# A slot table made by small matrix products, and a third expert product taken one block late, in a hybrid decoder layer

**Profile.** One profiled execution on the slowest core, in us unless ns is written; L12 is line 12 of the kernel. 1 busy time (PEld: TensorE's weight loads), 2 busy tenths in 40 slices (PEclk: granted clock), 3 DMA queues, 4 the chain that ended last, 5 costly groups with the idle time before them and its releaser, 6 DMA issues.

```text
span 1570.4 us, 21143 instructions
## 1 busy us (share of the span) xinstructions
PE 1397.3 (89%) x8197; PEld 1186.2 (76%) x8198; DVE 753.8 (48%) x839; ACT 637.9 (41%) x955; POOL 230.2 (15%) x302
## 2 busy tenths in 40 slices
PE   5999999899898879999998898937699999999980
PEld 4789998789744439999885598826588888888870
DVE  6554408511255543248004322777175444885557
ACT  6222324210266652036114311425164445775553
POOL 2000021000044420000000000437111111121110
PEclk7999999999999999999999899957899999999995
DMA  4111100211000041134010020376496665897678
GB/s 143 55 54 54 55 1 1 68 40 54 1 1 1 1 161 55 58 104 135 28 54 3 0 68 28 128 274 193 156 357 234 224 220 221 330 399 269 245 292 321
DMA packets 96137, 199.60 MB, mean 127 GB/s; under 512 B 4924, under 2 KB 39928, under 8 KB 96072
## 3 DMA queue, kind: packets, MB, share of 16 engines
q1 hardware_dynamic: 87784, 171.53, 30.6%
q0 software_dynamic: 8288, 27.17, 4.8%
HBM read 173.46 MB, written 25.22 MB: 127 GB/s over the span
## 4 chain that ended last, share of the span: by engine, by line
PE 78%; DVE 8%; issue 5%; ACT 4%; POOL 3%; DMA 2%; SPq 0%; POOLq 0%; DVEq 0%; ACTq 0%
PE psum L1546 14%; PE psum L1547 14%; PE psum L1548 14%; PE psum L1871 8%; PE psum L1864 5%; PE psum L1863 5%; PE psum L1862 5%; PE psum L1797 2%; PE psum L1728 2%; POOL slot_table L630 1%; PE psum L1845 1%; PE psum L1729 1%; PE psum L1533 1%; ACT work L888 1%; PE psum L1889 1%
## 5 line engine op out<-in xcount | busy, mean ns | idle before, releaser
L1546 PE MATMUL psum<-w_split,act_split 128*128 128x256 f32 x896 | 256.5, 286 | 10.8 <-DVE act_split L1276 5.0
L1547 PE MATMUL psum<-w_split,act_split 128*128 128x256 f32 x896 | 255.4, 285 | 0.0
L1548 PE MATMUL psum<-w_split,act_split 128*128 128x256 f32 x896 | 255.4, 285 | 0.0
L1862 PE MATMUL psum<-act_split,xT_split 128*128 128x256 f32 (+1 forms) x576 | 184.1, 320 | 2.6 <-DVE xT_split L1460 2.6
L1863 PE MATMUL psum<-act_split,xT_split 128*128 128x256 f32 (+1 forms) x576 | 183.9, 319 | 0.0
L1864 PE MATMUL psum<-act_split,xT_split 128*128 128x256 f32 (+1 forms) x576 | 183.8, 319 | 0.0
L1546 PEld LDWEIGHTS psum<-w_split,act_split 128*128 128x128 f32 x896 | 173.9, 194 | 12.8 <-DVE act_split L1276 5.9
L1547 PEld LDWEIGHTS psum<-w_split,act_split 128*128 128x128 f32 x896 | 173.9, 194 | 0.1
L1548 PEld LDWEIGHTS psum<-w_split,act_split 128*128 128x128 f32 x896 | 173.7, 194 | 0.0
L1546 PE MATMUL psum<-act_split,w_split 128*128 128x512 f32 x384 | 151.5, 395 | 9.3 <-DVE w_split L1017 9.3
L1547 PE MATMUL psum<-act_split,w_split 128*128 128x512 f32 x384 | 151.2, 394 | 0.0
(11 more groups left out here) (305 smaller groups left out, 2389.8 us busy)
## 6 DMA issues: line engine op xcount, KB each, us to landing
expert_raw_b<-in_w_e SPq DMA_DIRECT2D x64, 1024.0 KB, 8.4
expert_raw_a<-in_w_e SPq DMA_DIRECT2D x32, 1024.0 KB, 5.4
arena<-in_w_in SPq DMA_DIRECT2D x14, 1024.0 KB, 5.3
arena<-in_x SPq DMA_DIRECT2D x16, 512.0 KB, 6.8
arena<-expert_rows SPq DMA_DIRECT2D x16, 512.0 KB, 9.4
arena<-in_w_out SPq DMA_DIRECT2D x4, 1024.0 KB, 4.9
arena<-in_w_mk SPq DMA_DIRECT2D x4, 1024.0 KB, 4.8
arena<-in_w_mv SPq DMA_DIRECT2D x4, 1024.0 KB, 4.8
```

Source lines behind the costliest of these rows:

```text
L1546: te.matmul(o, lhs(0, k), rhs(0, k), start=(k == 0), stop=False)
L1547: te.matmul(o, lhs(0, k), rhs(1, k), start=False, stop=False)
L1548: last = te.matmul(o, lhs(1, k), rhs(0, k), start=False, stop=(k == n - 1))
L1862: te.matmul(o, xTs[0][:, k, :], w[0][:, k, cols], start=(k == 0), stop=False)
```

**Old kernel.**

| What | us |
|---|---|
| median of three runs | 1575.7 |
| the profiled execution's own time | 1572.12 |
| its span in the trace | 1570.4 |
| TensorE busy | 1397.3 (89%) |
| VectorE busy | 753.8 (48%) |
| ScalarE busy | 637.9 (41%) |
| GpSimd busy | 230.2 (15%) |
| TensorE busy in the stretch 1150 to 1500 us | 350.0 of 350 |
| the same in 1500 to 1545 us, and in 1545 to 1571 us | 26.0 and 0.0 |
| from the first gather's issue to the last third product's end | 1062.5 to 1526.0 |
| start of the last two third products (24 matmuls each) | 1502.45 and 1520.52 |
| one VectorE split of half a w1 matrix, mean | 2.29 |
| two ScalarE splits of half a w1 matrix | 3.71 |

**Computes.**

```python
SEQ, D_MODEL, D_EXPERT, N_GROUPS, EXP_PER_GROUP, TOP_K = 1024, 1024, 512, 4, 4, 2   # float32
x = x + parallel_mixer(rmsnorm(x), ...)      # mLSTM and stick-breaking attention
x = x + memory_attention(rmsnorm(x), rmsnorm(mem), ...)
h = rmsnorm(x, ln_ffn)
x = x + hier_moe(h, ...)
return rmsnorm(x, ln_final)

def hier_moe(h, ...):
    p_g = softmax(t @ w_rg + b_rg)                      # 4 groups, the best one is taken
    e_logits = (t @ w_re + b_re).reshape(n_tok, 4, 4)   # the best two experts in that group
    top_w, top_i = top_k(softmax(e_sel), 2); top_w = top_w / sum(top_w)
    gate = onehot_g * (p_sel * e_gate)
    for g in range(N_GROUPS):
        a = einsum('nd,edf->nef', t, w_e1[g])
        u = einsum('nd,edf->nef', t, w_e3[g])
        y = y + einsum('nef,efd->nd', silu(a) * u * gate[:, g, :, None], w_e2[g])
    return y
```

**Modification.**

- The slot table: each slot is split into a place (0 to 127) and a block. For every pair there is a one-hot row over places and a one-hot row over blocks multiplied by the destination; sixteen small matmuls add them up to the whole table in PSUM, and sixteen more give a table of gates. Nothing of it goes through DRAM.
- The third product of a block runs in the next block, after that one's two input products; w2 is split again in every block. The second input product fills one PSUM bank with 512 columns instead of two with 256.
- The eviction of the third product multiplies by the gate of each slot, and an indirect DMA with an add sends its rows to the residual rows in DRAM, instead of a plain one to a buffer of their own. The gather of three blocks on is issued ahead of that DMA. Padding slots add zeros to 128 spare rows.
- The tail loads 8 tiles of residual rows, and norms and stores them.
- The first two splits of w1 go from GpSimd to VectorE.

```diff
     h_d = nc.dram_tensor("normed_rows", (SEQ, D), F32).ap()
-    slot_d = nc.dram_tensor("slot_table", (SLOTS, 2), I32).ap()
-    y_d = nc.dram_tensor("expert_rows", (2 * SEQ + SLOTS, D), F32).ap()
-    x1_d = nc.dram_tensor("x1_rows", (SEQ, D), F32).ap().rearrange("(t p) d -> t p d", p=P)
+    sum_d = nc.dram_tensor("summed_rows", (SEQ + P, D), F32).ap()
+    x1_d = sum_d.rearrange("(t p) d -> t p d", p=P)
...
             with sp.Fori(0, E - 1) as e:
-                for q in range(NQ):
-                    sp.wait_ge(e_lo, e * NQ + q + 1)
+                for q in range(4):
+                    sp.wait_ge(e_lo, e * 4 + q + 1)
+                    load_piece(e + 1, q)
+                for q in range(4, NQ):
+                    sp.wait_ge(w2_kept, e * 2 + q - 3)
                     load_piece(e + 1, q)
...
-            sp.wait_ge(e_lo, E * NQ)
+            sp.wait_ge(w2_kept, 2 * E)
+            tot = sp.value_load(cum_i[0:1, E - 1:E], min_val=E, max_val=MAXB)
+            sp.wait_ge(y_stored, (tot + 2) * 16)
+            sp.wait_ge(xb_in, (tot + 2) * 16)
             for i in range(NT):
                 sp.dma_start(x1[:, i, :], x1_d[i]).then_inc(x_in[i], 16)
-            sp.wait_ge(table_set, 16 * 2 * NT)
-            tot = sp.value_load(cum_i[0:1, E - 1:E], min_val=1, max_val=MAXB)
-            sp.wait_ge(y_stored, tot * 16)
-            for i in range(NT):
-                for c in range(2):
-                    at = c * SEQ + i * P
-                    sp.dma_start(yg_t[i][c], y_d[at:at + P, :]).then_inc(yg_in[i], 16)
...
+            pool.wait_ge(table_made, 2)
+            gather_tokens(slot_of[:, 0, 0:1])
+            pool.wait_ge(xt_ready, 1)
+            gather_tokens(slot_of[:, 0, 1:2])
...
+            def add_rows(b, n):
+                pool.wait_ge(y_evac, b + 2)
+                rows_of(1, b, n)
+                g.indirect_dma_start(out=sum_d, out_offset=bass.IndirectOffsetOnAxis(ap=rows[:, 1:2], axis=0),
+                                     in_=yb, in_offset=None, compute_op=ALU.add).then_inc(y_stored, 16)
+            pool.wait_ge(xt_ready, 2)
+            rows_of(0, 2, 1)
+            gather_tokens(rows[:, 0:1])
+            tot = pool.value_load(cum_i[0:1, E - 1:E], min_val=E, max_val=MAXB)
+            with pool.Fori(0, tot - 1) as b:
+                pool.wait_ge(xt_ready, b + 3)
+                rows_of(0, b + 3, b * 2 + 2)
                 gather_tokens(rows[:, 0:1])
...
+                add_rows(b, b * 2 + 3)
+            add_rows(tot - 1, tot * 2)
...
+            def w2_hi_part(e, q, b):
+                act.wait_ge(moe_in[q], (e + 1) * 16)
+                act.wait_ge(y_ready, b + 1)
+                a(eparts[q][0], eraw[q], ACT.Copy).then_inc(w2_hi, 1)
...
+            def y_out(b):
+                act.wait_ge(y_ready, b + 1)
+                act.wait_ge(y_stored, (b + 1) * 16)
+                a(yb.rearrange("p (b n) -> p b n", b=2), psum[:, 2:4, :], ACT.Copy,
+                  scale=gate_of[:, bass.ds(b, 1)]).then_inc(y_evac, 1)
...
                 if nxt is not None:
                     for q in range(2, 4):
                         expert_hi(nxt, q)
-                act.wait_ge(y_ready, b + 2)
-                act.wait_ge(y_stored, b * 16)
-                a(yb.rearrange("p (b n) -> p b n", b=2), psum[:, 2:4, :], ACT.Copy).then_inc(y_evac, 1)
-                if nxt is not None:
-                    for q in range(4, NQ):
-                        expert_hi(nxt, q)
+                y_out(b)
+                act.wait_ge(ht_ready, b + 1)
+                a(hhTs[0], psum[:, 6, :].rearrange("p (k s) -> p k s", k=KF), ACT.Copy).then_inc(hhT_hi, 1)
+                for q in range(4, NQ):
+                    w2_hi_part(e, q, b)
...
-                act.wait_ge(moe_added, i + 1)
+                act.wait_ge(x_in[i], 48)
...
             for c, A in enumerate((re["A1"], re["A2"])):
                 link(v.tensor_tensor(M, A, re["pos"], ALU.mult))
-                link(v.tensor_reduce(pos_of[c], M, AX.XY, ALU.add))
+                link(v.tensor_reduce(pos[:, c, :], M, AX.XY, ALU.add))
+            hot = [P, 2, NT, NB]
+            link(v.tensor_copy(pos_i, pos))
+            link(v.tensor_scalar(at_i, pos_i, -P, None, ALU.bitwise_and))
+            dve.wait_ge(numbers_made, 5)
+            link(v.tensor_tensor(place, pos, at_i, ALU.subtract))
             for c in range(2):
-                link(v.tensor_copy(idx[:, c, :], pos_of[c]))
+                if c == 1:
+                    link(v.tensor_tensor(dest_of, dest_no.rearrange("p (c t) -> p c t", c=2), place, ALU.subtract))
+                    link(v.tensor_tensor(block_hot, block_at.unsqueeze(1).unsqueeze(1).broadcast_to(hot),
+                                         at_i.unsqueeze(3).broadcast_to(hot), ALU.is_equal))
+                    v.tensor_tensor(block_dest, block_hot, dest_of.unsqueeze(3).broadcast_to(hot), ALU.mult).then_inc(hot_made, 1)
+                v.tensor_tensor(place_hot[:, c], place_no.unsqueeze(1).broadcast_to([P, NT, P]),
+                                place[:, c, :].unsqueeze(2).broadcast_to([P, NT, P]), ALU.is_equal).then_inc(hot_made, 1)
...
+            dve.wait_ge(table_summed, 1)
+            v.tensor_tensor(slot_of[:, 1, :], psum[:, 7, 0:NB], pad_no, ALU.add).then_inc(table_made, 1)
+            dve.wait_ge(table_made, 1)
+            v.tensor_scalar(slot_of[:, 0, :], slot_of[:, 1, :], SEQ - 1, None, ALU.bitwise_and).then_inc(table_made, 1)
...
+            gate_cols = gates.unsqueeze(3).broadcast_to(hot)
+            link(v.tensor_tensor(block_gate[:, :, :, 0, :], block_hot, gate_cols, ALU.mult))
+            link(v.tensor_tensor(block_hot, block_hot, gate_cols, ALU.mult))
+            v.tensor_tensor(block_gate[:, :, :, 1, :], block_hot, block_gate[:, :, :, 0, :].bitcast(F32),
+                            ALU.subtract).then_inc(gates_hot, 1)
...
+            def w2_lo_part(e, q, b, keep):
+                dve.wait_ge(w2_hi, b * 2 + (q - 3))
+                dve.wait_ge(moe_in[q], (e + 1) * 16)
+                dve.wait_ge(y_ready, b + 1)
+                v.tensor_tensor(eparts[q][1], eraw[q], eparts[q][0].bitcast(F32), ALU.subtract).then_inc(w2_lo, 1)
+                if not keep:
+                    dve.wait_ge(w2_lo, b * 2 + (q - 3))
+                    dve.sem_inc(w2_kept, 1)
+            for q in range(2):
+                expert_lo(0, q)
...
+            dve.wait_ge(gates_summed, 1)
+            link(v.memset(gate_of[:, 0:1], 0.0))
+            link(v.tensor_copy(gate_of[:, 1:], psum[:, 7, NB:2 * NB]))
+            v.tensor_tensor(gate_of[:, 1:], gate_of[:, 1:], psum[:, 7, 2 * NB:3 * NB], ALU.add).then_inc(gate_made, 1)
+            for q in range(2, 4):
...
+            link(v.tensor_tensor(ended, cum[0:1, :].unsqueeze(1).broadcast_to([1, MAXB + 1, E]),
+                                 block_no[:].unsqueeze(2).broadcast_to([1, MAXB + 1, E]), ALU.is_le))
+            block_e = tile_cnt[0:1, :, :].rearrange("p e t -> p (e t)")[:, 0:MAXB + 1]
+            link(v.tensor_reduce(block_e, ended, AX.X, ALU.add))
+            v.tensor_copy(expert_of[:], block_e).then_inc(routed, 1)
...
                 b = dve.snap(blk, min_val=0, max_val=MAXB)
                 if nxt is not None:
+                    for q in range(2):
+                        expert_lo(nxt, q, b)
                 dve.wait_ge(sg_done, b + 2)
-                for q in range(2):
-                    cols = slice(F // 2 * q, F // 2 * (q + 1))
...
+                dve.wait_ge(u_ready, b + 1)
+                v.tensor_tensor(hh, sg, psum[:, 1, :], ALU.mult).then_inc(hh_done, 1)
                 x_lo(b + 2)
                 if nxt is not None:
-                    for q in range(2, NQ):
+                    for q in range(2, 4):
                         expert_lo(nxt, q, b)
+                dve.wait_ge(ht_ready, b + 1)
+                dve.wait_ge(hhT_hi, b + 1)
+                v.tensor_tensor(hhTs[1], psum[:, 6, :].rearrange("p (k s) -> p k s", k=KF),
+                                hhTs[0].bitcast(F32), ALU.subtract).then_inc(hhT_done, 1)
+                for q in range(4, NQ):
+                    w2_lo_part(e, q, b, nxt is None)
...
             for i in range(NT + 1):
-                if i < NT:
-                    dve.wait_ge(yg_in[i], 32)
-                    dve.wait_ge(x_in[i], 48)
-                    link(v.scalar_tensor_tensor(x1[:, i, :], yg_t[i][0], r1["w1"][:, i:i + 1], x1[:, i, :],
-                                                ALU.mult, ALU.add))
-                    v.scalar_tensor_tensor(x1[:, i, :], yg_t[i][1], r1["w2"][:, i:i + 1], x1[:, i, :], ALU.mult,
-                                           ALU.add).then_inc(moe_added, 1)
...
+            pe.wait_ge(hot_made, 2)
+            for c in range(2):
+                pe.wait_ge(hot_made, c + 2)
+                for i in range(NT):
+                    last = te.matmul(psum[:, 7, 0:NB], place_hot[:, c, i, :], block_dest[:, c, i, :],
 ```

(196 more changed lines are left out.)

75 lines of the change are left out of this document (17 added, 58 removed).

**Effect.** The edit cost 3.2% of the run time.

The changed kernel takes 1625.0 us (median of four runs, 1622.74 to 1627.4) against 1575.88 us: a ratio of 1.0318 (1.0291 to 1.0345), 49 us slower where 17 us less were forecast.

A forecast was written before the change was run, and what follows sets the result against it. It took TensorE to bound the kernel once experts run. Start -14, block -7.5, end of products +7.5, tail -10, last adding transfer +3, and adding transfers with later release +4 were summed to -17: 1559 us, range 1545 to 1574.

The forecast's parts named there:

- the later release of the third matrix: Experts' blocks: w2's buffer coming free later, together with the adding DMA transfers, may cost TensorE some +4 us.
- The strongest way to the other side: Experts' blocks: adding transfers so slow that each of 24 waits 2 us for DMA, 1600 us; slower given 0.08.
- The table: Start: slot table built in TensorE and VectorE removes waits of 13.8 and 2.0 us; net -14 with added work.
- The block: Each expert block: second input product in 24 matmuls instead of 48, some 0.3 us less, -7.5 us over 24.
- The end of the products: After the last but one third product: TensorE waits for an eviction, hidden rows and w2's split, some +7.5 us.
- The tail: First pair of rows to last norm: 4 MB loaded instead of 12, no gated sums, ScalarE sets the pace, -10 us.
- the last adding transfer: After the last block: the adding DMA reads as well as writes, +3 us on its final transfer.

**Why the prediction was wrong.**

**The main cause.** The change lost 49 us because SyncE issues the loads of w1 too late. One queue issues all weight loads in program order: w1 and w3 of an expert, then its w2. In the changed kernel w2 is split again from its landing buffer in every block, so that buffer comes free only at the end of an expert's last block. The wait for that stands ahead of the loads of the w1 and w3 that come after it, whose buffers have been free for long: in one block of the trace 14 us. The load of w1 then lands after 12.3 us, the split of w1 sits ahead of urgent work on ScalarE and VectorE, and TensorE stood still six times, each time in an expert of a single block, for 9.3 to 9.8 us, 56.7 us in all. With only the order of the loads changed, w1 and w3 two experts on ahead of the late w2, the kernel took 1554.12 us, 70.9 us less. With the loads of an expert held in the kernel before until the last split of the present one, so that w1 comes late there too, it took 1623.58 instead of 1573.83 us. The Trainium skill, DMA: Bandwidth & Descriptors, section Anatomy of one DMA — SWDGE (gpsimd) path, says that DMA engines do not wait on semaphores and that any such wait happens on the issuing sequencer before dispatch. The trace agrees: the buffer of w1 was free at 1522.1 us, and SyncE issued its load at 1536.42, right behind the loads of w2 for whose buffer it had waited.

**The step that failed** is the one that put "the later release of the third matrix", together with the adding transfers, at some +4 us. It took both as a question of how near DMA is to its rate where experts of one block follow each other (near 400 GB/s). It did not ask what stands behind the load of w2 in the same queue. The load of w2 itself is in time: TensorE waits for w2 only once, 7.7 us at the very end, and that is for its split. In place of +4 us, the late loads cost 70.9 us by the run with only the order changed. Of this, 56.7 us are the six waits. Behind each, 8 to 12 products take 0.43 us instead of 0.23, which is TensorE at its lower level (1.2 GHz) after standing still for more than 9 us; the granted clock of the stretches 1300 to 1400 and 1400 to 1500 us was 0.86, and 1.00 in both with the order of the loads changed. Between two of the waits a block takes 30.64 us (1360.12 to 1390.76) instead of 17.73, 12.9 us more; six times that is an estimated 77 us, near the 70.9 measured and the 75.7 us between the two spans (1625.0 and 1549.3).

**The strongest way to the other side** was named as adding transfers so slow that each of 24 blocks waits 2 us, 1600 us in all (by its own numbers 1559 + 48 is 1607, or 1603 without the +4). A loss came, but by another way: a plain DMA in place of the adding one, with the addition left out, gave 12.3 us back and left 49.9 of the 56.7 us of waits. With the order of the loads changed as well, the plain DMA gave 9.5 us.

**The other terms**, read in the run with only the order of the loads changed, where nothing hides them:

- The table, forecast -14 with everything at the start. The wait of 13.8 us for the third gather and one of 2.0 us are gone, as forecast. But the first gather was forecast 3.5 us later, and it was issued 3.5 us earlier in the changed kernel (1059.01 us, before 1062.49). The new table is longer work; what was missed is that two small VectorE operations of the router took 4.52 and 4.38 us before, and 0.22 and 0.19 us now. Little of that reached the products. Sixteen products of the gate table and eight filler transposes stand ahead of the first block's transposes (1061.01 to 1066.41 us), so the first input product starts only 2.1 us earlier (1070.62, before 1072.76), and two new waits of 1.5 and 1.4 us follow in the first block, with seven products at 0.43 us behind. What the other terms leave of the difference of the spans (1570.4 and 1549.3) is about -14 for the start. That this is the forecast is luck in part: a gain that was not forecast and losses that were not forecast came out about even.
- The block. Forecast 0.3 us less, -7.5 in all; 48 products of 0.12 us against 24 of 0.23 give 0.24 us, 5.8 in all. The period went from 18.07 to 17.73 us in a block that nothing disturbs, and to 17.79 in the mean of 22 blocks (1101.51 to 1492.83 us), some 7 us over 24 blocks.
- The end of the products, where the last third product has nothing left to hide behind. Forecast +7.5 us; TensorE waits 7.7 us for the split of the last w2. The forecast left out that TensorE starts again at the lower level: the last third product takes 8.3 us and not 5.5.
- The tail, which loads 4 MB instead of 12 and has no gated sums. Forecast -10, and +3 for the last adding transfer. From the end of the last product to the end of the span it went from 44.4 to 33.6 us, -10.8; the adding transfer cost 2.7 us of it (6.07 us, plain 3.34), so the gain on loads and sums was 13.5 us where 10 were forecast.

Forecast was -17 us for the sum, and the kernel with the order of the loads changed is at -19.7: the gains were real, and the late loads cost 3.6 times as much.

The tail of the changed kernel, from its chain of waits, shows the new pace:

```profile
1594.19 6.07 DMA summed_rows<-arena,rows
1600.28 3.42 DMA arena<-summed_rows
1603.72 1.16 ACT arena L986 x2
1604.90 0.30 ACT lnt L987
1605.43 1.05 ACT arena L986 x2
```

A tile takes some 1.6 us on ScalarE (1.9 were forecast), where VectorE took about 3.7 us a tile before.

**What to carry to other kernels.**

When a change lets a buffer go later, look at everything issued behind the wait for it in the same queue, not only at that buffer's own deadline. Loads in one queue should stand in the order in which their buffers come free. Here different leads in one loop (two experts ahead for w1 and w3, one for w2) turned a loss of 49 us into a gain of 20. A wait for a load, put ahead of urgent work on an engine that runs in order, passes the lateness on to engines that have nothing to do with the load.

**What the runs showed of the hardware.**

Two small VectorE operations took some twenty times longer beside GpSimd work. In the kernel before, from VectorE's and GpSimd's views over time:

```profile
1039.79 4.52 DVE L1373 TENSOR_TENSOR_SCAN work<-work 128x32 f32<-128x32 f32 x1
1044.34 4.38 DVE L1374 SCALAR_TENSOR_TENSOR work<-work 128x32 f32<-128x32 f32 x1
...
1050.04 0.22 DVE L1373 TENSOR_TENSOR_SCAN work<-work 128x32 f32<-128x32 f32 x1
1050.30 0.19 DVE L1374 SCALAR_TENSOR_TENSOR work<-work 128x32 f32<-128x32 f32 x1
```

```profile
1039.72 8.96 POOL L611 TENSOR_TENSOR act_split<-expert_raw_a,act_split 128x2048 fp32r<-128x2048 f32 x2 [14.28 <-ACT act_split L926]
```

The two long ones fill just the time of GpSimd's two splits, and the same operations afterwards take 0.22 and 0.19 us. After the change VectorE makes those splits (4.48 us for two), and the first pass takes 0.22 us too:

```profile
1040.34 0.22 DVE L1365 TENSOR_TENSOR_SCAN work<-work 128x32 f32<-128x32 f32 x1
```

No run moved only these splits, so the cause is read from the overlap and not shown by an experiment. The Trainium skill, GPSIMD Engine Reference, section Specifications, says that GpSimd's SBUF interfaces are shared with VectorE, with contention for VectorE instructions that have two SBUF inputs; both slow ones have two, and the trace fits.

The adding indirect DMA of 128 rows of 4 KB lands 6.07 us after issue where it runs alone, behind the last block, and the plain one 3.34 us in the same place, and GpSimd's own part of it is 1.60 us instead of 1.00.
